# Two experts in one gather, rounded-and-rest products in gather and scatter, silu at the gate pieces

## Chip, cores and metric

One core of a Trainium2 chip runs the whole program in one launch. The metric is the device time of that core in microseconds, from the start of the program to its end; lower is better. All times here are of that core.

## What is computed

The reference is a decoder of two layers on 256 tokens of width 1024, in float32. Each layer has a token mixer (forgetting attention beside a spatial gating unit, one projection in and one out) and a channel mixer. The channel mixer of layer 0 is a dense SwiGLU of width 2816. That of layer 1 is a mixture of 8 experts of width 3584, of which each token uses two:

```python
def swiglu(h, w_gate_up, w_down, d_ff):
    gu = jnp.einsum('...d,df->...f', h, w_gate_up)
    act = jax.nn.silu(gu[..., :d_ff]) * gu[..., d_ff:]
    return jnp.einsum('...f,fd->...d', act, w_down)

def moe_swiglu(h, w_router, w_gate_up_exp, w_down_exp):
    ...
    logits = jnp.einsum('nd,de->ne', xt, w_router).astype(jnp.float32)
    top_vals, top_idx = lax.top_k(logits, TOP_K)
    top_w = jax.nn.softmax(top_vals, axis=-1)
    gates = jnp.sum(jax.nn.one_hot(top_idx, N_EXPERTS, dtype=jnp.float32) * top_w[..., None], axis=1)
    ...
    for e in range(N_EXPERTS):
        out = out + gates[:, e:e + 1] * swiglu(xt, w_gate_up_exp[e], w_down_exp[e], D_FF_EXPERT)
```

The weights are float32 and come from device memory once: 8 experts of 44 MB each are most of the 474 MB read.

## The kernel before

**Pieces.** All weights stream through in pieces of 1 MB (128 partitions by 2048 numbers). SyncE loads them in a fixed order into 6 slots of `raw` (`load`, L434 to L439); a slot is free again when `raw_used` says that its piece has been split. ScalarE (ACT) rounds a piece into `w_hi` (`write_hi`, L354 to L360), a type that TensorE multiplies in one pass; VectorE (DVE) writes the rest, piece minus rounded piece, into `w_lo` (`write_lo`, L362 to L367). There are 3 slots of `w_hi` and `w_lo` (`STAGED`), so ACT may round piece n only when TensorE has finished piece n-3 (semaphore `used`). `product` (L1275 to L1281) is three matmuls for one float32 product: rounded by rounded, rounded by rest, rest by rounded. A piece of an expert is 12 such matmuls with 512 moving columns.

**An expert.** `ffn_order` gives 7 steps of gate (2 pieces), up (2) and, one step late, down (2), 42 pieces an expert: gate(s,0), gate(s,1), up(s,0), up(s,1), down(s-1,0), down(s-1,1). `gate(s,h)` here means the kind, the step and the half. After up(s,1) the value silu(gate) times up of the step is formed on ACT and DVE (`silu`, L561; `gated`, L928), then transposed on TensorE (`act_transposed`, L1319) and split again (`act_hi`, `act_lo`). TensorE waits for `sil_ready` of the step before at gate(s,0), since both use bank 0 of PSUM.

**The order of each queue is written out by hand.** On ACT and DVE the loop over `main` splits piece j and then does what belongs behind piece j-2 (`behind`); DVE does `beside` in between. Each engine works its queue in order, so a wait holds back every later split.

**Gather and scatter.** Tokens of an expert (at most 128 in the normal case) are gathered by products with a 0/1 matrix. `gather` (L1503) multiplies `htok` (tokens by features, float32, L686 and L1101) by `pick` (L1121), 16 float32 matmuls of 128 columns into banks 6 and 7; ACT and DVE split the result into `hT_hi` and `hT_lo` (`gathered`, L692; `gathered_lo`, L1124). The gather for expert e+1 stands on TensorE behind up(6,1) of expert e. `scatter` (L1512) brings expert e's result `ye` back with 4 float32 matmuls of 512 columns whose stationary side is `pickgT`, the transposed pick matrix with the gate weight in it; it stands behind gate(0,1) of expert e+1, and `added` (L1131) adds its two halves into `yacc`. A second pass over the experts (`over`) exists for experts with more than 128 tokens; it is skipped when none has.

## Time and profile before

| What | Time before |
|---|---|
| Median of 3 runs | 1582.84 us (1581.25 to 1583.1) |
| The profiled execution's own time | 1589.06 us |
| Its span in the profile | 1587.3 us |
| Mean granted TensorE clock | 0.974 of full speed |

The profile is of one execution. PE is TensorE's matmul side, PEld its weight loads, DVE is VectorE, ACT ScalarE, POOL GpSimd, SP SyncE. Over the span PE is busy 93% of the time, DVE 81%, ACT 59%. By stages of the span: 0 to 188 us the mixer of layer 0, to 400 us the dense part, to 545 us the mixer of layer 1, to 566 us the router and the first gather, to 1574 us the eight experts, then the end. Records of matmuls overlap, so the cost of one in a row of them is the distance of their starts and not the duration in its record. A float32 matmul shows as two records.

### The profile page before, as it was taken

To read this page: it belongs to the slowest core of one execution; us is meant where nothing else is said; L and a number is where in the kernel's file an instruction comes from. 1 tells how busy PE (TensorE), PEld (TensorE's weight loads), DVE (VectorE), ACT (ScalarE), POOL (GpSimd) and SP (SyncE) were. 2 spreads that over 40 slices of the span, in tenths; PEclk is the share of its full clock that TensorE was granted. 3 is DMA by queue.
4 is the path that set the end of the run, shared out by engine and by line. 5 is a ranking of instruction groups with operands and counts; after the bars stand their busy time and mean duration, and the time that the engine had idled before them with its cause. 6 is when DMAs were issued, how large, how long until landed. Compare 5 with 4: busy or idle time off the path is not lost.

```text
span 1587.3 us, 17342 instructions
## 1 busy us (share of the span) xinstructions
PE 1478.1 (93%) x7049; PEld 1225.6 (77%) x7049; DVE 1280.4 (81%) x1020; ACT 935.4 (59%) x771; POOL 34.1 (2%) x46
## 2 busy tenths in 40 slices
PE   3897789999798889999999999999999999999996
PEld 2787668888787778878878888887887887887884
DVE  7776687884776478889888888988988888988886
ACT  1336433333436457767767767776776766776773
POOL 1000000000100100000000000000000000000000
PEclk9998899999898899999999999999999999999998
DMA  9963687876473369989989999999999998999992
GB/s 357 304 236 106 219 291 264 303 260 234 157 244 117 106 224 356 384 308 362 371 325 347 374 341 339 358 351 334 360 350 336 353 384 306 367 371 318 356 378 86
DMA packets 211800, 473.82 MB, mean 299 GB/s; under 512 B 10832, under 2 KB 15096, under 8 KB 211712
## 3 DMA queue, kind: packets, MB, share of 16 engines
q1 hardware_dynamic: 205344, 468.83, 82.6%
q10 hardware_dynamic: 6368, 3.79, 0.9%
q8 instruction: 58, 0.95, 0.2%
q14 instruction: 30, 0.25, 0.0%
HBM read 471.54 MB, written 1.05 MB: 298 GB/s over the span
## 4 chain that ended last, share of the span: by engine, by line
PE 86%; DVE 7%; issue 2%; ACT 2%; DMA 1%; ACTq 1%; POOL 1%; SPq 0%; POOLq 0%; DVEq 0%
PE ps L1279 26%; PE ps L1281 25%; PE ps L1280 25%; DVE ada_acc L846 3%; PE ps L1508 2%; PE ps L1324 2%; PE ps L1519 2%; DVE w_lo L366 1%; DMA raw<-in_w_in_dram 1%; PE ps L1426 1%; POOL rstd L784 1%; ACTq L483 0%; PE ps L1257 0%; PE ps L1486 0%; PE ps L1254 0%
## 5 line engine op out<-in xcount | busy, mean ns | idle before, releaser
L366 DVE TENSOR_TENSOR w_lo<-raw,w_hi 128x2048 fp32r<-128x2048 f32 (+1 forms) x399 | 908.2, 2281 | 140.8 <-ACT w_hi L360 138.5
L360 ACT ACTIVATE w_hi<-raw 128x2048 fp32r<-128x2048 f32 (+1 forms) x399 | 760.4, 1908 | 326.3 <-PE ps L1281 279.9
L1279 PE MATMUL ps<-w_hi,hT_hi 128*128 128x512 f32 (+1 forms) x1248 | 493.4, 395 | 19.9 <-ACT scratch L565 6.1
L1281 PE MATMUL ps<-w_hi,hT_lo 128*128 128x512 f32 (+1 forms) x1248 | 484.9, 389 | 0.0
L1280 PE MATMUL ps<-w_lo,hT_hi 128*128 128x512 f32 (+1 forms) x1248 | 484.2, 388 | 0.0
L1279 PEld LDWEIGHTS ps<-w_hi,hT_hi 128*128 128x128 f32 x1248 | 235.7, 189 | 77.3 <-issue 15.5
L1280 PEld LDWEIGHTS ps<-w_lo,hT_hi 128*128 128x128 f32 x1248 | 235.9, 189 | 48.5 <-issue 2.4
L1281 PEld LDWEIGHTS ps<-w_hi,hT_lo 128*128 128x128 f32 x1248 | 235.4, 189 | 48.9
L1279 PE MATMUL ps<-w_hi,actT_hi 128*128 128x512 f32 x536 | 215.8, 403 | 1.5 <-DVE actT_lo L938 1.5
L1281 PE MATMUL ps<-w_hi,actT_lo 128*128 128x512 f32 x536 | 209.4, 391 | 0.0
L1280 PE MATMUL ps<-w_lo,actT_hi 128*128 128x512 f32 x536 | 208.7, 389 | 0.0
L846 DVE SCALAR_TENSOR_TENSOR ada_acc<-raw,c_act,ada_acc 128x512 f32<-128x512 f32 x168 | 127.7, 760 | 6.3 <-DMA raw<-in_w_ada_dram 0.4
L1279 PEld LDWEIGHTS ps<-w_hi,actT_hi 128*128 128x128 f32 x536 | 100.8, 188 | 23.2 <-DVE actT_lo L938 4.3
L1281 PEld LDWEIGHTS ps<-w_hi,actT_lo 128*128 128x128 f32 x536 | 100.6, 188 | 22.1
L1280 PEld LDWEIGHTS ps<-w_lo,actT_hi 128*128 128x128 f32 x536 | 100.9, 188 | 19.2 <-issue 0.2
L571 ACT ACTIVATE actT_hi<-ps 128x512 fp32r<-128x512 f32 (+1 forms) x68 | 39.7, 593 | 79.6 <-PE ps L1324 79.6
L565 ACT ACTIVATE scratch<-ps 128x512 f32<-128x512 f32 (+1 forms) x68 | 39.6, 592 | 58.2 <-PE ps L1281 58.2
L938 DVE TENSOR_TENSOR actT_lo<-ps,actT_hi 128x512 fp32r<-128x512 f32 (+1 forms) x68 | 45.5, 677 | 30.4 <-ACT actT_hi L571 30.4
L1279 PE MATMUL ps<-hT_hi,w_hi 128*128 128x256 f32 x128 | 39.8, 311 | 9.2 <-DVE hT_lo L919 9.2
L784 POOL TENSOR_TENSOR rstd<-ms,neg_half 128x1 f32<-128x1 f32 (+1 forms) x22 | 17.9, 813 | 1388.9 <-DVE ms L899 1388.9
L932 DVE TENSOR_TENSOR scratch<-scratch,ps 128x512 f32<-128x512 f32 (+1 forms) x68 | 45.3, 673 | 2.7 <-ACT scratch L565 2.7
L1324 PE MATMUL ps<-ident,scratch 128*128 128x128 f32 x268 | 39.4, 272 | 2.5 <-DVE scratch L932 2.5
(179 smaller groups left out, 859.2 us busy)
## 6 DMA issues: line engine op xcount, KB each, us to landing
raw<-in_w_gate_up_exp_dram SPq DMA_DIRECT2D x224, 1024.0 KB, 6.8
raw<-in_w_down_exp_dram SPq DMA_DIRECT2D x112, 1024.0 KB, 6.9
raw<-in_w_ada_dram SPq DMA_DIRECT2D x48, 1024.0 KB, 6.4
raw<-in_w_in_dram SPq DMA_DIRECT2D x20, 1024.0 KB, 5.2
raw<-in_w_gate_up_dense_dram SPq DMA_DIRECT2D x20, 1024.0 KB, 6.6
raw<-in_w_down_dense_dram SPq DMA_DIRECT2D x11, 1024.0 KB, 5.0
raw<-in_w_out_dram SPq DMA_DIRECT2D x8, 1024.0 KB, 5.4
raw<-in_w_gate_up_dense_dram SPq DMA_DIRECT2D x4, 512.0 KB, 4.3
```

What stands on the lines that cost most here:

```text
L360: act.activation(shaped(w_hi, m % STAGED, key), shaped(raw, slot, key), ACT.Copy).then_inc(hi_ready, 1)
L366: nc.vector.tensor_tensor(shaped(w_lo, m % STAGED, key), shaped(raw, n % RAW, key), shaped(w_hi, m % STAGED, key).bitcast(F32), ALU.subtra ...
L565: a = act.activation(sil[:, b, 0:w], bank(2 * b)[:, 0:w], ACT.Silu)
L571: a = act.activation(actT_hi[:, 0:w // P, c0 + b * P:c0 + (b + 1) * P], bank(tbank(b))[:, 0:w].rearrange("p (t n) -> p t n", n=P), ACT.Copy)
L784: nc.gpsimd.tensor_tensor(rstd[:, request, tiles], ms[:, request, tiles], neg_half[:, tiles], ALU.pow).then_inc(rstd_ready, n)
L846: ins = V.scalar_tensor_tensor(acc, w[:, k, :], c_act[:, kc:kc + 1], acc, ALU.mult, ALU.add)
L932: l = V.tensor_tensor(act_t[:, b, 0:w], sil[:, b, 0:w], bank(2 * b + 1)[:, 0:w], ALU.mult)
L938: l = V.tensor_tensor(actT_lo[:, 0:w // P, c0 + b * P:c0 + (b + 1) * P], bank(tbank(b))[:, 0:w].rearrange("p (t n) -> p t n", n=P), actT_h ...
L1279: mm(dst, s_hi, m_hi, start=start, stop=False, skip_group_check=True)
L1280: mm(dst, s_hi, m_lo, start=False, stop=False, skip_group_check=True)
L1281: return mm(dst, s_lo, m_hi, start=False, stop=last, skip_group_check=True)
L1324: l = nc.tensor.transpose(bank(tbank(b))[:, t * P:(t + 1) * P], act_t[:, b, t * P:(t + 1) * P], ident[:, :])
```

## The change

1. **Gather for two experts.** `pick` has 256 columns, for experts e and e+1 with e even; `hT_hi` and `hT_lo` hold both experts' tokens side by side (they had room for 256). There are 4 gathers instead of 8. Each is cut in two halves of 4 feature blocks: behind up(6,1) and behind down(5,1) of experts 1, 3 and 5 (`GATHER_AFTER`); the first gather has both halves at once, the second into banks 2 and 3.
2. **Rounded part and rest.** The tokens are split once into `htok_hi` (ACT) and `htok_lo` (DVE), and `ye` of each expert into `ye_hi` (ACT, 1024 columns) and `ye_lo` (DVE, 1024 columns, after `ye_hi`). The 0/1 matrices are exact in the rounded type, so each product is two one-pass matmuls.
3. **The gate weight** is no longer in the pick matrix; `added` multiplies by it in the addition. One transposition of `pick` per pair, at gate(2,1) of the even expert, serves both scatters.
4. **`silu` behind gate(s,1)** instead of behind up(s,1), in the dense part and the experts; `gated` on DVE now waits itself for the products of up(s,1).
5. In the router's stretch DVE writes `w_lo` of the first two pieces before the logits instead of one, builds the pick matrices before the gate weights, and works the weights after the first gather's split.

The new tiles lie where the mixers' scratch ends its use. The diff, cut to this:

```diff
+    GATHER_AFTER = (("up", SE - 1, 1), ("down", SE - 2, 1))
+    def group(tag, e):
+        return PAIRS + e if tag == "over" else e // 2
+    def more_pairs(tag, e):
+        return tag == "exp" and e % 2 and e < E - 1
+    def block_of(tag, e):
+        return e % 2 if tag == "exp" else 0
...
 # scalar engine
-            act.wait_ge(htok_ps, 1)
-            act.activation(htok[:, 0, :], bank(0, 2), ACT.Copy).then_inc(htok_act, 1)
+            for i in range(NT):
+                act.wait_ge(htok_ps, i + 1)
+                act.activation(htok_hi[:, i, :], bank(2 * i, 2), ACT.Copy).then_inc(htok_hi_ready, 1)
...
-            def gathered(q):
-                act.wait_ge(gath_ps, q + 1)
-                for b in range(2):
-                    act.activation(slots(hT_hi, b), bank(6 + b).rearrange("p (k t) -> p k t", t=P), ACT.Copy).then_inc(hT_hi_ready, 1)
+            def gathered(g, r):
+                act.wait_ge(gath_ps, 2 * g + r + 1)
+                act.activation(slots(hT_hi, r, g), gathered_ps(r, g), ACT.Copy).then_inc(hT_hi_ready, 1)
...
-                if kind == "up" and h == 1:
+                if kind == "gate" and h == 1:
                     silu(step, 1, HALF, key)
-                    if s == SE - 1 and tag == "exp" and e < E - 1:
-                        gathered(q + 1)
+                if more_pairs(tag, e) and (kind, s, h) in GATHER_AFTER:
+                    gathered(group(tag, e) + 1, GATHER_AFTER.index((kind, s, h)))
...
                 if kind == "down" and (s, h) == (SE - 1, 1):
                     products_done(act, key)
-                    act.activation(ye[:, 0, 0:HALF], bank(4), ACT.Copy).then_inc(ye_act, 1)
+                    act.activation(ye_hi[:, :], bank(4, 2), ACT.Copy).then_inc(ye_hi_ready, 1)
...
 # vector engine
-            def gated(step, B, w):
+            def gated(step, B, w, key):
+                products_done(dve, key)
                 dve.wait_ge(sil_ready, step + 1)
...
-            write_lo(dve, main[0])
+            for key in main[:AHEAD - 1]:
+                write_lo(dve, key)
...
+            def token_lo(i):
+                dve.wait_ge(htok_hi_ready, i + 1)
+                V.tensor_tensor(htok_lo[:, i, :], bank(2 * i, 2), htok_hi[:, i, :].bitcast(F32), ALU.subtract).then_inc(htok_lo_ready, 1)
...
-                    V.tensor_tensor(yacc[:, i, :], yacc[:, i, :], bank((6, 4)[i], 2), ALU.add).then_inc(yacc_done, 1)
+                    V.scalar_tensor_tensor(yacc[:, i, :], bank((6, 4)[i], 2), gate[:, i, e:e + 1], yacc[:, i, :], ALU.mult, ALU.add).then_inc(yacc_done, 1)
...
-                    V.tensor_copy(ye[:, 0, HALF:D], bank(5)).then_inc(ye_dve, 1)
+                    dve.wait_ge(ye_hi_ready, q + 1)
+                    V.tensor_tensor(ye_lo[:, :], bank(4, 2), ye_hi[:, :].bitcast(F32), ALU.subtract).then_inc(ye_lo_ready, 1)
...
 # tensor engine
-            pe.wait_ge(htok_act, 1)
-            pe.wait_ge(htok_dve, 1)
+            pe.wait_ge(htok_lo_ready, NT)
...
+                for k in range(4):
+                    cols = slice((4 * r + k) * P, (4 * r + k + 1) * P)
                     for i in range(NT):
-                        l = mm(bank(6 + k // 4)[:, (k % 4) * P:(k % 4 + 1) * P], htok[:, i, k * P:(k + 1) * P],
-                               pick[:, i, :], start=(i == 0), stop=(i == NT - 1))
+                        mm(dst[:, k, :], htok_hi[:, i, cols], pick[:, i, 0:n], start=(i == 0 and k * n % HALF == 0), stop=False, skip_group_check=True)
+                        l = mm(dst[:, k, :], htok_lo[:, i, cols], pick[:, i, 0:n], start=False, stop=(i == NT - 1), skip_group_check=True)
...
-                        l = mm(bank((6, 4)[i] + half), pickgT[:, i * P:(i + 1) * P], ye[:, 0, half * HALF:(half + 1) * HALF],
-                               start=True, stop=True)
+                        mm(dst, back, ye_hi[:, cols], start=True, stop=False)
+                        l = mm(dst, back, ye_lo[:, cols], start=False, stop=True)
```

How the queues stand at the places that the prediction speaks of. Names in brackets are semaphores; in the changed kernel the line of `write_hi` is L382, that of `silu` L600, of `gathered` L731, of `act_hi` L606, of the `ye` copy L748.

ScalarE before, at the gather behind expert 1: the roundings are of down(5,0) and down(5,1), then down(6,0), then down(6,1), and expert 2's gate(0,0) and gate(0,1); L713 is the copy of `ye`:

```order
L360 ACTIVATE w_hi<-raw 128x2048 [waits used,landed5]
L360 ACTIVATE w_hi<-raw 128x2048 [waits used,landed0]
L565 ACTIVATE scratch<-ps 128x512 [waits act_ready,used]
L696 ACTIVATE hT_hi<-ps 128x4x128 [waits gath_ps]
L696 ACTIVATE hT_hi<-ps 128x4x128
L360 ACTIVATE w_hi<-raw 128x2048 [waits used,landed1]
L571 ACTIVATE actT_hi<-ps 128x4x128 [waits T_ps]
L360 ACTIVATE w_hi<-raw 128x2048 [waits used,landed2]
L360 ACTIVATE w_hi<-raw 128x2048 [waits used,landed3]
L360 ACTIVATE w_hi<-raw 128x2048 [waits used,landed4]
L713 ACTIVATE scratch<-ps 128x512 [waits used]
```

ScalarE in the changed kernel, the same roundings:

```order
L382 ACTIVATE w_hi<-raw 128x2048 [waits used,landed5]
L382 ACTIVATE w_hi<-raw 128x2048 [waits used,landed0]
L731 ACTIVATE hT_hi<-ps 128x1024 [waits gath_ps]
L382 ACTIVATE w_hi<-raw 128x2048 [waits used,landed1]
L606 ACTIVATE actT_hi<-ps 128x4x128 [waits T_ps]
L382 ACTIVATE w_hi<-raw 128x2048 [waits used,landed2]
L731 ACTIVATE hT_hi<-ps 128x1024 [waits gath_ps]
L382 ACTIVATE w_hi<-raw 128x2048 [waits used,landed3]
L382 ACTIVATE w_hi<-raw 128x2048 [waits used,landed4]
L748 ACTIVATE ye_hi<-ps 128x1024 [waits used]
```

The `silu` has left this stretch, and the gather's two copies stand apart, each with its own wait for `gath_ps`: the first ahead of the rounding of down(6,0), as both did, the second now ahead of that of gate(0,0).

ScalarE before, in expert 2: the roundings are of up(0,1), gate(1,0), gate(1,1), then up(1,0), up(1,1), then down(0,0):

```order
L360 ACTIVATE w_hi<-raw 128x2048 [waits used,landed0]
L360 ACTIVATE w_hi<-raw 128x2048 [waits used,landed1]
L360 ACTIVATE w_hi<-raw 128x2048 [waits used,landed2]
L565 ACTIVATE scratch<-ps 128x512 [waits act_ready,used]
L360 ACTIVATE w_hi<-raw 128x2048 [waits used,landed3]
L360 ACTIVATE w_hi<-raw 128x2048 [waits used,landed4]
L571 ACTIVATE actT_hi<-ps 128x4x128 [waits T_ps]
L360 ACTIVATE w_hi<-raw 128x2048 [waits used,landed5]
```

ScalarE in the changed kernel, the same roundings:

```order
L382 ACTIVATE w_hi<-raw 128x2048 [waits used,landed0]
L600 ACTIVATE routed<-ps 128x512 [waits act_ready,used]
L382 ACTIVATE w_hi<-raw 128x2048 [waits used,landed1]
L382 ACTIVATE w_hi<-raw 128x2048 [waits used,landed2]
L382 ACTIVATE w_hi<-raw 128x2048 [waits used,landed3]
L382 ACTIVATE w_hi<-raw 128x2048 [waits used,landed4]
L600 ACTIVATE routed<-ps 128x512 [waits act_ready,used]
L606 ACTIVATE actT_hi<-ps 128x4x128 [waits T_ps]
L382 ACTIVATE w_hi<-raw 128x2048 [waits used,landed5]
```

The first `silu` of an expert has moved ahead of the roundings of gate(1,0) and gate(1,1), and the second stands directly ahead of the transposed copy.

VectorE before, in the router's stretch, from the copy of the second half of the tokens to the slot comparisons (L1121 builds `pick`, which the gather waits for):

```order
L1101 COPY scratch<-ps 128x1024 [waits htok_ps]
L1104 TENSOR_TENSOR gate<-gate,sel 128x16 [waits gexp_ready,sel_ready]
L1105 TENSOR_REDUCE gden<-gate 128x2 [waits dve_seq]
L1106 RECIPROCAL gden<-gden 128x2 [waits dve_seq]
L1108 TENSOR_SCALAR gate<-gate,gden 128x8 [waits dve_seq]
L1108 TENSOR_SCALAR gate<-gate,gden 128x8
L1111 SCALAR_TENSOR_TENSOR posm<-ps,sel 128x16 [waits pos_ps]
L1112 TENSOR_SCALAR posm<-posm 128x16 [waits dve_seq]
L1121 TENSOR_SCALAR scratch<-scratch,posm 128x128 [waits dve_seq]
L1121 TENSOR_SCALAR scratch<-scratch,posm 128x128
L1170 TENSOR_REDUCE most<-ps 1x1
L1171 TENSOR_SCALAR wide<-most 1x1 [waits dve_seq]
```

VectorE in the changed kernel, from there to the split of the first gather:

```order
L1144 TENSOR_TENSOR htok_lo<-ps,htok_hi 128x1024 [waits htok_hi_ready]
L1149 SCALAR_TENSOR_TENSOR posm<-ps,sel 128x16 [waits pos_ps,sel_ready]
L1150 TENSOR_SCALAR posm<-posm 128x16 [waits dve_seq]
L1157 TENSOR_SCALAR pick<-routed,posm 128x128 [waits dve_seq]
L1157 TENSOR_SCALAR pick<-routed,posm 128x128 x3
L1144 TENSOR_TENSOR htok_lo<-ps,htok_hi 128x1024 [waits htok_hi_ready]
L1206 TENSOR_REDUCE most<-ps 1x1
L1207 TENSOR_SCALAR wide<-most 1x1 [waits dve_seq]
L1208 TENSOR_SCALAR wide<-ps 1x8
L388 TENSOR_TENSOR w_lo<-raw,w_hi 128x2048 [waits hi_ready]
L1163 TENSOR_TENSOR hT_lo<-ps,hT_hi 128x1024 [waits hT_hi_ready] x2
```

The five instructions on the gate weights (L1104 to L1108) have left the way to the pick matrices; one subtraction of 1024 columns stands ahead of these and one behind them, and the gather now waits for both.

## Rows read from the trace of the kernel before

**Rows 1.** The page, part 1: busy us (share of the span) xinstructions
```profile
PE 1478.1 (93%) x7049; PEld 1225.6 (77%) x7049; DVE 1280.4 (81%) x1020; ACT 935.4 (59%) x771; POOL 34.1 (2%) x46
```

**Rows 2.** Stretches: us, busy us (xinstructions) by engine, granted clock, DMA share, GB/s
```profile
545.00:575.00 30.00, 25.74 (x128) 24.08 (x129) 19.04 (x35) 13.48 (x13) 0.00 (x0) 0.75 0.31 107
827.20:953.40 126.20, 125.51 (x576) 102.43 (x575) 109.71 (x67) 89.00 (x59) 0.00 (x0) 1.00 0.96 348
841.00:931.00 90.00, 90.00 (x426) 75.00 (x425) 79.38 (x46) 64.52 (x43) 0.00 (x0) 1.00 1.00 369
```

**Rows 3.** Chain that ended last: start us, us, engine and line, count
```profile
800.94 3.57 PE ps L1508 x32
821.64 3.43 PE ps L1519 x8
830.57 0.61 ACT scratch L565
...
956.74 0.60 ACT scratch L565
...
1569.28 0.61 ACT scratch L713
```

**Rows 4.** Waits: us in total, times, longest us
```profile
PE ps L1279 <- ACT scratch L565: 6.1, 8, 1.3
...
SPq L439 <- DVE w_lo L366: 1154.2, 393, 26.2
```

**Rows 5.** Timeline of PE, layer 1, projection q: start us, us, shape, count
```profile
417.15 0.28 PE L1279 MATMUL ps<-hT_hi,w_hi 128*128 128x256 f32 x1
...
419.91 0.28 PE L1281 MATMUL ps<-hT_hi,w_lo 128*128 128x256 f32 x1
```

**Rows 6.** Timeline of PE, expert 2: up (0,1), then gate (1,0)
```profile
827.65 0.39 PE L1279 MATMUL ps<-w_hi,hT_hi 128*128 128x512 f32 x1
...
829.69 0.39 PE L1279 MATMUL ps<-w_hi,hT_hi 128*128 128x512 f32 x1
...
831.22 0.50 PE L1279 MATMUL ps<-w_hi,hT_hi 128*128 128x512 f32 x1 [0.69 <-ACT scratch L565]
```

**Rows 7.** Groups by line and form: busy us, mean ns, idle before
```profile
L366 DVE TENSOR_TENSOR w_lo<-raw,w_hi 128x2048 fp32r<-128x2048 f32 x395 | 903.3, 2292 | 140.3 <-ACT w_hi L360 138.0
...
L360 ACT ACTIVATE w_hi<-raw 128x2048 fp32r<-128x2048 f32 x395 | 756.1, 1916 | 321.9 <-PE ps L1281 275.5 <-DMA raw<-in_w_in_dram 41.0 <-DMA raw<-in_w_gate_up_dense_dram 5.3
...
L1136 DVE TENSOR_TENSOR scratch<-scratch,ps 128x1024 f32<-128x1024 f32 x16 | 18.9, 1218 | 2.6 <-PE ps L1519 2.6
...
L952 DVE SCALAR_TENSOR_TENSOR x_sb<-scratch,rstd,x_sb 128x1024 f32<-128x1024 f32 x8 | 10.3, 1284 | 1.2 <-POOL rstd L784 0.9
...
L686 ACT ACTIVATE scratch<-ps 128x1024 f32<-128x1024 f32 x1 | 1.0, 1025 | 3.9 <-PE ps L1490 3.9
```

**Rows 8.** Timeline of VectorE, dense step 0
```profile
219.07 1.29 DVE L932 TENSOR_TENSOR scratch<-scratch,ps 128x512 f32<-128x512 f32 x2 [0.41 <-ACT scratch L565]
```

**Rows 9.** Timeline from the router to the first expert
```profile
557.59 0.18 DVE L1104 TENSOR_TENSOR gate<-gate,sel 128x16 f32<-128x16 f32 x1
...
558.90 0.48 DVE L1121 TENSOR_SCALAR scratch<-scratch,posm 128x128 f32<-128x128 f32 x2
...
559.52 5.44 PE L1508 MATMUL ps<-scratch 128*128 128x128 f32 x32 [1.90 <-DVE scratch L1121]
...
566.47 0.47 PE L1279 MATMUL ps<-w_hi,hT_hi 128*128 128x512 f32 x1 [1.50 <-DVE hT_lo L1128]
...
576.92 1.28 ACT L565 ACT_TABLE_LOAD   x1
...
578.87 0.50 PE L1279 MATMUL ps<-w_hi,hT_hi 128*128 128x512 f32 x1 [1.26 <-ACT scratch L565]
```

**Rows 10.** Timeline of VectorE, expert 2: two pieces' w_lo
```profile
839.87 4.63 DVE L366 TENSOR_TENSOR w_lo<-raw,w_hi 128x2048 fp32r<-128x2048 f32 x2 [0.69 <-ACT w_hi L360]
```

**Rows 11.** Transfers into raw, 575 to 1550 us
```profile
DMA to landing us min/median/max: 4.8/6.8/9.0
```

More of the change, by code:

```diff
@@ L174, in hybrid_fox_sgu_moe @@
         KIB = 256
-        scratch = sb("scratch", [P, 58 * KIB])
+        mixers = ExitStack()
+        scratch = mixers.enter_context(nc.sbuf_tensor("scratch", [P, 58 * KIB], F32))
+        mixers.close()
+        htok_hi = sb("htok_hi", [P, NT, D], F32R)
+        htok_lo = sb("htok_lo", [P, NT, D], F32R)
+        ye_hi = sb("ye_hi", [P, D], F32R)
+        ye_lo = sb("ye_lo", [P, D], F32R)
+        pick = sb("pick", [P, NT, 2 * P], F32R)
+        pickT = sb("pickT", [P, 2, T], F32R)
+        routed = sb("routed", [P, 30 * KIB])
         def at(kib, size_kib):
@@ new lines, in _, with pick_slots @@
+            link(V.scalar_tensor_tensor(posm[:, :, :], bank(4)[:, 0:NT * E].rearrange("p (i e) -> p i e", i=NT), 1.0, sel[:, :, :], ALU.add, ALU.mult))
+            link(V.tensor_scalar(posm[:, :, :], posm[:, :, :], -1.0, None, ALU.add))
+            def pick_slots(tag, *experts):
+                places = iota[:, P:2 * P] if tag == "over" else iota[:, 0:P]
+                for i in range(NT):
+                    for b, e in enumerate(experts):
+                        l = V.tensor_scalar(pick[:, i, b * P:(b + 1) * P], places, posm[:, i, e:e + 1], None, ALU.is_equal)
+                l.then_inc(pick_ready, 1)
@@ new lines, in behind @@
+            def behind(key):
+                tag, e, kind, s, h = key
+                q = turn(tag, e)
+                step = SD + q * SE + s
+                if kind == "up" and h == 1:
+                    gated(step, 1, HALF, key)
+                if more_pairs(tag, e) and (kind, s, h) in GATHER_AFTER:
+                    gathered_lo(group(tag, e) + 1, GATHER_AFTER.index((kind, s, h)))
+                if kind == "gate" and (s, h) == (1, 1):
+                    act_lo(step - 1, 1, HALF, lambda b: 2)
+                if kind == "down" and h == 0 and s < SE - 1:
+                    act_lo(step + 1, 1, HALF, lambda b: 2, act_column(tag, s + 1))
+                if kind == "down" and (s, h) == (SE - 1, 1):
+                    dve.wait_ge(ye_hi_ready, q + 1)
+                    V.tensor_tensor(ye_lo[:, :], bank(4, 2), ye_hi[:, :].bitcast(F32), ALU.subtract).then_inc(ye_lo_ready, 1)
@@ L1107, in _ @@
             for i in range(NT):
-                V.tensor_scalar(gate[:, i, :], gate[:, i, :], gden[:, i:i + 1], None, ALU.mult)
-            dve.wait_ge(pos_ps, 1)
-            link(V.scalar_tensor_tensor(posm[:, :, :], bank(4)[:, 0:NT * E].rearrange("p (i e) -> p i e", i=NT), 1.0, sel[:, :, :], ALU.add, ALU.mult))
-            link(V.tensor_scalar(posm[:, :, :], posm[:, :, :], -1.0, None, ALU.add))
-            def pick_slots(dst, tag, e, gated_, ready):
-                places = iota[:, P:2 * P] if tag == "over" else iota[:, 0:P]
-                for i in range(NT):
-                    if gated_:
-                        l = V.tensor_scalar(dst[:, i, :], places, posm[:, i, e:e + 1], gate[:, i, e:e + 1], ALU.is_equal, ALU.mult)
-                    else:
-                        l = V.tensor_scalar(dst[:, i, :], places, posm[:, i, e:e + 1], None, ALU.is_equal)
-                l.then_inc(ready, 1)
@@ L1185, in _ @@
                 behind(key)
[L1186 removed]
+            added("exp", E - 1)
             def close(turns):
@@ L1299, in moving_weights, with ffn_piece @@
                 l.then_inc(used, 1)
-            def ffn_piece(key, B, s_first, s_last, ready=None, w=HALF):
+            def ffn_piece(key, B, s_first, s_last, ready=None, w=HALF, first=0):
                 kind, s, h = key[-3:]
```

224 lines of the change are left out of this document (115 added, 109 removed).

## Prediction

> **What bounds the kernel now.** I read the page's totals first: TensorE is busy 93% of the span, VectorE 81%, ScalarE 59% [rows 1]. Shares over a whole span mix stages, so next come the stretches. In the expert stage TensorE is busy 125.51 of 126.20 us at the full granted clock, 1.00, while VectorE has 109.71 and ScalarE 89.00; around the router and the first gather the clock is down at 0.75 and TensorE at 25.74 of 30 us [rows 2]. The chain of waits says the same: one expert follows another every 126.17 us (830.57 to 956.74), and what stands in the chain between the pieces is a gather of 3.57 us, a scatter of 3.43 us and a silu [rows 3]. Last, the list of waits. TensorE's one repeated wait in the experts is for silu, 6.1 us in 8 times. The loads wait for slots, 1154.2 us in sum, so transfers are ahead of the work and not behind it [rows 4]. Whatever leaves TensorE's queue in the expert stage is therefore worth its full length, as long as the chain that feeds it (round on ScalarE, rest on VectorE, three slots deep) and the transfers keep up.
>
> **Scatter.** Before, 4 float32 matmuls of 512 columns take 3.43 us; they show as 8 records, two passes each, longer per pass than a rounded one [rows 3]. Now there are 8 rounded matmuls. The nine starts from 827.65 to 829.69 us stand 2.04 us apart, 0.227 us each [rows 6]; 8 of them are 1.82 us, and I add 0.1 for the start of a new stationary side: 1.92. The gain is 1.51 us, seven times between experts: **10.6 us**. The eighth belongs to the end, below.
>
> **Gather.** Before, each of the seven inner gathers takes 3.57 us: 25.0. Now three pairs of halves do it, each half 16 rounded matmuls of 256 columns. Such matmuls with a changing stationary side ran in the mixer at full clock: 23 distances between 417.15 and 419.91 us, 0.12 us each [rows 5]. A half is 1.92 plus 0.1 for its start, six halves 12.1. The gain is **12.9 us**. The four transpositions of the pick matrix per two experts stay as many as they were.
>
> **Silu.** In expert 2 the matmul that should start 0.68 us after 829.69 starts at 831.22, having waited for silu: 0.85 us lost [rows 6]. This is once in each of seven experts, 6.0 us. Behind gate(s,1) the silu is done two pieces earlier, before up(0,1) ends, and the wait goes. In the first expert a table load of 1.28 us stands ahead of it and TensorE starts at 578.87 after idling 1.26 [rows 9]. There the load and the silu now stand ahead of the rounding of gate(1,0), so about 0.2 of that stays; I take 1.1 off. Together **7.1 us**. In the dense part the silu of step 0 also leaves the chain, but VectorE was busy with a `w_lo` until 0.41 us before it took over [rows 8], so only **0.4 us** comes back. What is late next there is that `w_lo`.
>
> **Router to first expert.** The gather started at 559.52 and ran 5.44 us [rows 9], longer than the 3.57 of the later ones [rows 3], as the clock is down in part of this stretch [rows 2]. Two things move its start. The gate weights' five small instructions leave the way: they lie, with the two on the positions, in the 1.3 us between 557.59 and 558.90 [rows 9], and I take 0.9 of it. Against this, two more comparisons come in (two took 0.48 [rows 9]) and the second subtraction of the tokens' rest (1.22, the form of L1136 [rows 7]), for which the gather waits. It starts some 0.8 us later. But the first expert now waits only for the first half's split: 16 matmuls, 1.9 us at full clock and 3.4 at half, then 1.02 on ScalarE and 1.22 on VectorE [rows 7], with the second half behind them on TensorE. Half the clock doubles the 0.12. From 560.3 this gives 564.5 to 566.0, where it was 566.47 [rows 9]; if the clock stays low for both halves, 567.3. I take **0.5 us** gained, within +2 and -1.
>
> **The end.** After the last piece ScalarE took a half row from 1569.28 [rows 3], while VectorE took the other. Now ScalarE takes 1024 columns (1.02) and VectorE the rest after it (1.22 [rows 7]): 1.6 us more. The scatter gives back 1.5. The two additions follow faster than one scatter half, so they stand in line, each 1.28 as a fused form (L952 [rows 7]) instead of 1.22. Net **0.3 us lost**; if the clock fell in the wait of 2.4 us it would be 1.9 more.
>
> **The feeding chain.** A plain piece takes TensorE 12 times 0.227, 2.73 us. Its `w_hi` may start when piece n-3 is done, and rounding and rest take 1.92 and 2.29 [rows 7] of the 5.46 there are: some 1 us to spare. With a silu or a transposed copy in the queue it is less: before, the two `w_lo` that follow the transposed copy run from 839.87 to 844.50 [rows 10], so the first of them is ready at 842.2, half a microsecond before its piece starts at 842.7 (48 starts of 0.227 and 0.6 for transposes and new starts on from 831.22 [rows 6]). The tightest new place is behind a gather. Count from the end of up(6,1): half gather to 2.0, down(5,0), transposes and down(5,1) to 7.9, second half to 9.9, down(6,0) and down(6,1) to 15.4, when gate(0,0) of the next expert starts. ScalarE can copy the second half at 10.1, round gate(0,0) from 11.2 to 13.1, while VectorE writes the second half's rest until 12.4, and VectorE has the piece's rest at 15.4: nothing to spare. The seven places with an addition of 2.6 us on VectorE behind a scatter of only 1.9 leave 0.3. VectorE's own work hardly changes: it loses the weighted pick (4 comparisons per two experts) and gains 0.5 per `ye`. I book **0.4 us lost**, with 0 and 7 (a microsecond at each of seven boundaries) as its ends.
>
> **Transfers.** An expert's 42 pieces are 44.0 MB. Forecast pace: 126.17 less 1.5, 1.85 and 0.85 is 122.0 us, so 361 GB/s are asked. Over 90 us without a boundary the engines delivered 369 GB/s at a share of 1.00 [rows 2], and no load took longer than 9.0 us to land, with a median of 6.8 [rows 11]. A slot is free when piece n-6 has its rest, so some 12.5 us (6 pieces of 2.8 less 1.92 and 2.29) before piece n is rounded. I cost this at nothing; that it becomes the bound is the second rival. The Trainium skill (HBM Reference, Specifications) gives an effective share of about 358 GB/s per core when both cores of a pair stream; by it an expert could not go under 123.0 us and the gain would be 8 us smaller. The 369 of this trace stands above that figure.
>
> **Sum.** 10.6 + 12.9 + 7.1 + 0.4 + 0.5 - 0.3 - 0.4 = 30.8 us off the profiled execution's 1589.06, or 1558.3; its span would be 1556.5. The runs shown have a median 6.2 us lower, so I carry the difference over: 1582.8 - 30.8 = **1552.0 us**.
>
> **Rivals.**
> *The feeding chain becomes the bound.* The second copy of each gather, `ye_hi` with its 1024 columns and the fused additions make VectorE late, and TensorE waits about a microsecond at each of seven boundaries and loses the last slack behind each silu. For it: the slack of 0 to 0.5 above, and VectorE already 87% busy [rows 2]. Against it: it has 0.44 us free per piece and catches up within two. Price 4 to 10 us, so 1556 to 1562. Chance 0.17.
> *The transfers become the bound.* If the 369 GB/s were reached only because boundaries gave time to catch up, and the whole-expert rate of 348 [rows 2] were the most there is, experts would stay at 126 us and only the entry and the dense part would gain: about 1581. Half way between the two rates, at 358, an expert takes 123 us and the kernel 1560. The landing times speak against it. Chance 0.07, nearly all for the middle.
> *The new products are not one-pass.* If `pick`, `htok_hi` and `ye_hi` were multiplied at the float32 rate, 3.57 us for 2048 columns or 1.74 ns a column [rows 3], a pair's 32 matmuls of 256 would take 14.2 us instead of two gathers' 7.1, and a scatter 6.9 instead of 3.43: 3 x 7.1 and 8 x 3.4 lost, 7.5 gained by silu, about 1624. This is slower; it decides from about 0.95 ns a column, twice what [rows 5, 6] show. The declared type is that of `w_hi`, which shows single records. Chance 0.02.
>
> **How the numbers follow.** The forecast, with chance 0.74, has its own range of 1549 to 1556 from the entry, the end and the chain. To leave out no more than 2 in 10 I take 1547 to 1563, which adds the first rival and most of the second. A measurement here tells 0.2%, some 3 us, from no change. Faster by more than that: 0.95 (forecast, first rival, most of the second); within it: 0.02; slower: 0.03.
>
> **What would show it.** Each scatter and half gather in the timeline with 1.9 to 2.1 us and one record per matmul; the wait of TensorE for silu gone from the list; the distance between the `silu` of step 0 of one expert and of the next at 120 us where no gather lies between (126.2 less 3.6, 1.5 and 0.85) and 124 where one does, 122 on average; landing times below 12 us. The forecast is wrong if TensorE shows waits for `w_lo` of over 0.5 us at the boundaries, if ScalarE waits for `raw` in the expert stage, or if the granted clock in it falls below 1.00.

## The result, and the profile after

The changed kernel takes **1547.76 us** (median of 4 runs, 1545.71 to 1551.99) against 1582.97 (1581.25 to 1588.7) of the kernel before, measured beside it: a ratio of 0.9771, 95% interval 0.9748 to 0.9794. Forecast were 1552.0 and a range of 1547 to 1563; the ratio on the 1582.84 that was given makes 1546.6, just outside the low end. The profiled execution took 1548.11 with a span of 1546.3.

The page of the changed kernel, part 1 (busy us, share of the span, instructions) answers to [rows 1]:

```profile
PE 1444.1 (93%) x6921; PEld 1210.1 (78%) x6921; DVE 1276.5 (83%) x993; ACT 938.1 (61%) x764; POOL 34.0 (2%) x46
```

Stretches of the changed kernel (us, busy us of PE, PEld, DVE, ACT, POOL with instructions, granted clock, DMA share, GB/s) answer to [rows 2]; the second is 900 us of experts:

```profile
545.00:575.00 30.00, 26.81 (x130) 23.52 (x130) 22.43 (x35) 16.72 (x14) 0.00 (x0) 0.87 0.48 170
600.00:1500.00 900.00, 900.00 (x4120) 746.49 (x4119) 807.44 (x460) 661.57 (x430) 0.00 (x0) 1.00 1.00 364
```

TensorE is busy for the whole of these 900 us. Its list of waits, from 545 us to the end (us in total, times, longest), holds three entries, none of them between pieces of the experts; silu, 6.1 us in [rows 4], is gone:

```profile
PE ps L1555 <- DVE htok_lo L1144: 2.6, 1, 2.6
PE ps L1569 <- issue: 2.4, 1, 2.4
PE ps L1321 <- DVE hT_lo L1163: 0.6, 1, 0.6
```

The timeline of TensorE (start, us, line, operands, shape) shows a half gather and a scatter. The first two lines are the first and the last of 16 matmuls, 0.12 apart; the next piece starts 1.91 after the first (before: a whole gather of 3.57 per expert [rows 3]). A scatter's 8 matmuls run from 806.41 to the piece at 808.27, 1.86 us (before 3.43):

```profile
785.64 0.28 PE L1555 MATMUL ps<-pick,htok_hi 128*128 128x256 f32 x1
...
787.43 0.28 PE L1556 MATMUL ps<-pick,htok_lo 128*128 128x256 f32 x1
...
806.41 0.40 PE L1569 MATMUL ps<-ye_hi,pickT 128*128 128x512 f32 x1
...
808.04 0.39 PE L1570 MATMUL ps<-ye_lo,pickT 128*128 128x512 f32 x1
808.27 0.39 PE L1321 MATMUL ps<-w_hi,hT_hi 128*128 128x512 f32 x1
```

Scatters now stand 123.38 and 119.86 us apart by turns, mean 121.6 (before 126.17 each).

**Where the time went.** The two spans differ by 41.0 us, more than the medians (35.2); the profiled execution of before was 6.1 us above its median. Of the 41.0, 7.1 lie ahead of the first router product, and 6.3 of these in the mixer of layer 0, which the change doesn't touch (0.2 ahead of 131 us, the rest from there to its end). Part of it is easily seen: the attention products of layer 0 start at nearly the same time, 131.25 and 131.05, and take 8.39 us in the one trace and 5.54 in the other, for the same 48 matmuls. The granted clock of 135 to 139 us was 0.50 in the first and 1.00 in the second. Lines of the timeline, of before and then of the changed kernel:

```profile
131.25 8.39 PE L1426 MATMUL ps<-scratch 128*128 128x64 f32 x48 [0.87 <-DVE scratch L1025]
```
```profile
131.05 5.54 PE L1468 MATMUL ps<-scratch 128*128 128x64 f32 x48 [0.88 <-DVE scratch L1064]
```

Over all traces of this study the first router product starts anywhere from 537.5 to 545.9 us, for one and the same kernel too (538.76 and 542.44 for the changed one). So traces are compared from that product on. There the kernel went from 1041.4 to 1007.5 us, 33.9 less: 0.2 less up to the first piece of the first expert, 35.1 less from there to the start of the last `ye`, and 1.4 more behind it. The kernels in the table are those of the experiments below. From before over e1, e6 and e2 to the changed kernel each step is one part of the change, so these steps add up to the whole by construction; e3 stands beside them.

| from the trace, us | before | e1 | e6 | e2 | e3 | changed | booked, before to changed |
|---|---|---|---|---|---|---|---|
| router product to first piece | 20.61 | 20.59 | 18.85 | 18.05 | 18.90 | 20.41 | -0.5 |
| first piece to last scatter | 1003.61 | 995.06 | 993.32 | 983.91 | 985.25 | 970.08 | -30.2 + 1.6 |
| scatter to scatter | 126.17 | 125.10 | 124.87 | 123.29 | 123.29 | 123.38 / 119.86 | 124 / 120 |
| last `ye` to the end of the span | 18.02 | | | | | 19.43 | +0.3 |

(In the kernels with the rounded scatter, e2, e3 and the changed one, the last scatter starts 1.6 us later behind the last piece, as `ye_lo` follows `ye_hi` there: the wait is 2.42 instead of 0.83. The second line of the table holds that. So e6 to e2 is 9.4 in it, and 11.0 without that wait.)

### The profile page after: what moved, and what is told of

It is laid out like the page before. It is cut to its first block, busy times and chain, and to the rows that moved or that the text cites. A ratio compares the mean times of both kernels' runs of the same rounds, so it can differ in the third digit from the quotient of the medians.

```text
span 1546.3 us, 17114 instructions
## 1 busy us (share of the span) xinstructions
PE 1444.1 (93%) x6921; PEld 1210.1 (78%) x6921; DVE 1276.5 (83%) x993; ACT 938.1 (61%) x764; POOL 34.0 (2%) x46
## 4 chain that ended last, share of the span: by engine, by line
PE 87%; DVE 7%; issue 2%; DMA 1%; ACT 1%; ACTq 1%; POOL 1%; SPq 0%; POOLq 0%; DVEq 0%
PE ps L1321 26%; PE ps L1323 26%; PE ps L1322 26%; DVE ada_acc L883 3%; PE ps L1366 2%; DVE w_lo L388 1%; DMA raw<-in_w_in_dram 1%; PE ps L1468 1%; PE ps L1569 1%; PE ps L1299 1%; POOL rstd L821 1%; PE ps L1570 1%; PE ps L1555 1%; ACTq L518 0%; PE ps L1556 0%
## 5 line engine op out<-in xcount | busy, mean ns | idle before, releaser
L382 ACT ACTIVATE w_hi<-raw 128x2048 fp32r<-128x2048 f32 (+1 forms) x399 | 760.0, 1907 | 276.6 <-PE ps L1323 234.6
L606 ACT ACTIVATE actT_hi<-ps 128x512 fp32r<-128x512 f32 (+1 forms) x68 | 39.5, 590 | 96.5 <-PE ps L1366 96.5
L600 ACT ACTIVATE routed<-ps 128x512 f32<-128x512 f32 x56 | 33.5, 599 | 40.8 <-PE ps L1323 40.8
L971 DVE TENSOR_TENSOR routed<-routed,ps 128x512 f32<-128x512 f32 x56 | 38.1, 680 | 0.0
L1322 PE MATMUL ps<-hT_lo,w_hi 128*128 128x256 f32 x128 | 37.9, 296 | 0.0
```

The source lines that it names most:

```text
L382: act.activation(shaped(w_hi, m % STAGED, key), shaped(raw, slot, key), ACT.Copy).then_inc(hi_ready, 1)
L600: a = act.activation(act_tiles(step)[0][:, b, 0:w], bank(2 * b)[:, 0:w], ACT.Silu)
L606: a = act.activation(actT_hi[:, 0:w // P, c0 + b * P:c0 + (b + 1) * P], bank(tbank(b))[:, 0:w].rearrange("p (t n) -> p t n", n=P), ACT.Copy)
L971: l = V.tensor_tensor(act_[:, b, 0:w], sil_[:, b, 0:w], bank(2 * b + 1)[:, 0:w], ALU.mult)
L1322: mm(dst, s_hi, m_lo, start=False, stop=False, skip_group_check=True)
```

## The experiments

**e1: only the silu moved.** The kernel before, with

```
-                if kind == "up" and h == 1:
+                if kind == "gate" and h == 1:
                     silu(step, 1, HALF, key)
-                    if s == SE - 1 and tag == "exp" and e < E - 1:
-                        gathered(q + 1)
+                if (kind, s, h) == ("up", SE - 1, 1) and tag == "exp" and e < E - 1:
+                    gathered(q + 1)
```

the same in the dense part, and a wait of VectorE for the up piece ahead of `gated`.

> The kernel before with one part of the change: silu behind gate(s,1), in the dense part and the experts. Theory A (the gain of the whole change is what leaves TensorE's queue, with the slow restarts behind each stop counted): seven stops of 0.98 us (from 829.69 to 833.39, where four steps of 0.68 should stand) and one of 1.54, less 0.2 that stays, so 8.2 us less than before, near 1574.6, and no wait for silu in TensorE's list; the scatter and gather keep 3.43 and 3.59. Theory B (moving silu also unloads the queue of ScalarE behind up(s,1), so that the feeding chain stops costing elsewhere): 12 us or more less. By the prediction's own term it would be 7.5 us.

Measured: 1574.31 us (1573.04 to 1580.26), 8.9 under the median of the kernel before beside it, ratio to that kernel 0.9951 [0.9932, 0.9969]; every ratio below is to the kernel before too. Scatters stand 125.10 apart, so 1.07 us came back per expert and 8.55 over all eight, where 0.85 and 7.1 were booked. One stop stays, and it is not silu's. In the timeline of e1 the matmuls at 927.38 to 927.84 are the last three of down(5,1). Piece down(6,0) begins with the one at 928.17, which starts when `actT_lo` is there (927.43 plus 0.68 is 928.11):

```profile
927.38 0.39 PE L1280 MATMUL ps<-w_hi,actT_hi 128*128 128x512 f32 x1
927.43 0.68 DVE L939 TENSOR_TENSOR actT_lo<-ps,actT_hi 128x512 fp32r<-128x512 f32 x1
...
927.84 0.39 PE L1282 MATMUL ps<-w_hi,actT_lo 128*128 128x512 f32 x1
...
928.17 0.50 PE L1280 MATMUL ps<-w_hi,actT_hi 128*128 128x512 f32 x1
```

The matmul at 928.17 should have come at 928.07. The start after it comes 0.33 later instead of 0.227. The kernel before has the same stop, with starts 0.33 and 0.34 apart around 936.59.

**e2: the old float32 gather, one expert at a time, in the changed kernel.**

```
-    GATHER_AFTER = (("up", SE - 1, 1), ("down", SE - 2, 1))
+    GATHER_AFTER = (("up", SE - 1, 1), ("up", SE - 1, 1))
-    PAIRS = E // 2
+    PAIRS = E
-        l = mm(dst[:, k, :], htok_lo[:, i, cols], pick[:, i, 0:n], ...)
+        l = mm(dst[:, k, :], htok[:, i, cols], pick[:, i, 0:n].bitcast(F32), ...)
```

> The changed kernel with the gather of the kernel before: 16 float32 matmuls of 128 columns for one expert behind up(6,1), tokens kept in float32; scatter, weight in the addition and silu stay changed. Theory A: seven gathers of 3.59 instead of six halves of 1.93, so 13.5 us slower than the changed kernel in the experts, near 1561. Theory B: with less slack in the feeding chain it is the chain that pays, and the difference is 10 or less. At the first gather it may differ by 1 us either way.

Measured: 1559.21 (1557.1 to 1565.71), 0.986 [0.9836, 0.9885], so 11.5 us over the changed kernel. In the experts it is 13.8, near the 13.5 expected. At the first gather 2.4 us come back (18.05 us from the router product to the first piece against 20.41): the gather starts 12.9 instead of 14.3 us after that product, as no rest of the tokens has to be made. A gather in the timeline of e2 takes 3.49 us to the start of the next piece, whose second start comes 0.31 later instead of 0.227; 3.58 with that:

```profile
786.07 3.73 PE L1553 MATMUL ps<-pick,htok 128*128 128x128 f32 x32
789.56 0.48 PE L1320 MATMUL ps<-w_hi,actT_hi 128*128 128x512 f32 x1
789.87 0.40 PE L1321 MATMUL ps<-w_lo,actT_hi 128*128 128x512 f32 x1
```

**e3: the gather rounded, but for one expert at a time** (`PAIRS = E`, one bank for each half, 14 halves of 16 matmuls of 128 columns).

> The changed kernel with one-pass gathers for one expert at a time: 14 halves of 16 matmuls with 128 columns instead of 6 halves with 256. It tells what pairing gives. If a matmul of 128 columns costs 0.06 us, half that of 256, a half is 1.0 us and the kernel is 2 to 4 us slower than the changed one. If each costs 0.11 us or more, as the float32 records of 128 columns did (3.57 us for 32), a half is 1.8 us and it is 13 to 14 us slower: then all of the gather's gain is in the pairing.

Measured: 1562.16 (1561.68 to 1564.84), 0.9872 [0.9856, 0.9889], which e2's interval overlaps. The timeline of e3 shows a rounded matmul of 128 columns every 0.111 us; 16 of them take 1.73 to 1.74, where the change needs 1.91 for 256 columns:

```profile
797.36 0.28 PE L1551 MATMUL ps<-pick,htok_lo 128*128 128x128 f32 x1
797.47 0.27 PE L1550 MATMUL ps<-pick,htok_hi 128*128 128x128 f32 x1
797.58 0.28 PE L1551 MATMUL ps<-pick,htok_lo 128*128 128x128 f32 x1
797.69 0.28 PE L1550 MATMUL ps<-pick,htok_hi 128*128 128x128 f32 x1
```

Two halves are 3.47, and the distance is 123.29 as with float32 (3.49). **Rounding alone gives the inner gathers nothing; the gain comes when a rounded matmul also takes twice the columns, which costs nearly the same**, so one set of 32 serves two experts. The fourth case, two experts in one float32 gather, was not run. My estimate from the traces is that it would give little: a float32 record of 512 columns stands 0.429 us from the next in the scatter of before, 0.84 ns a column, so 0.21 for 256 columns and 6.9 us for the 32 records of a pair, against twice 3.58. So pairing is not shown to be worth anything without rounding.

**e4: half the bytes.** The experts' pieces load only the first half of their rows; the other half of each slot keeps what lay in it, so the experts compute with other weights.

```
+                if key[0] == "exp":
+                    half = dst.shape[1] // 2
+                    dst, src = dst[:, 0:half], src[:, 0:half]
```

> The changed kernel, in which each piece of an expert loads only the first half of its rows (leaves out half of the experts' weights, so its output is not the reference's). Theory A: transfers cost nothing in the changed kernel, the same time within 2 us, and the landing time falls from 7.4 to about 4 us. Rival (transfers hold the experts' pace at 361 GB/s): 4 us or more faster, with the distance from scatter to scatter under 119.8 and 123.4 us.

Measured: 1550.11 (1545.89 to 1553.45), 0.9792 [0.9769, 0.9814]; scatters 123.35 and 119.86 apart, as in the changed kernel. Loads took 3.1/3.7/5.7 us to land (least, median, most), against 5.0/7.4/9.2. The stretch answers to the second one above:

```profile
600.00:1500.00 900.00, 900.00 (x4121) 746.51 (x4120) 807.50 (x460) 660.94 (x430) 0.00 (x0) 1.00 0.60 182
```

A DMA share of 1.00 at 364 GB/s was no bound. The rival of the transfers is out.

**e5: one more copy on ScalarE** behind each inner second half gather.

```
+                    if r and 0 < g < PAIRS:
+                        act.activation(tmp_e[:, 0, 0:HALF], x_sb[:, 0, 0:HALF], ACT.Copy)
```

> The changed kernel with one more ScalarE copy of 512 columns (a form that took 0.5 to 0.6 us) directly behind the copy of each inner second half gather, so ahead of the rounding of gate(0,0): 3 places. The theory on record, that there is nothing to spare behind a second half gather (ScalarE, then VectorE, have gate(0,0) ready as TensorE comes to it): the distance between scatters with a gather in it grows from 123.38 to 123.8 or 124.0, and TensorE shows three waits of about 0.5 us at gate(0,0); 1.5 us in all. Rival, that there is slack of over 0.6 us in that place: distances stay at 123.38 and 119.86 and no wait shows.

Measured: 1553.24 (one run). The distances with a gather are 123.88 to 123.92, the others 119.86 as before, 1.57 us more from the first piece to the last scatter. All three waits are where they were expected, at gate(0,0); the timeline of e5 shows the first:

```profile
805.59 0.50 PE L1323 MATMUL ps<-w_hi,hT_hi 128*128 128x512 f32 x1 [0.28 <-DVE w_lo L388]
805.93 0.40 PE L1324 MATMUL ps<-w_lo,hT_hi 128*128 128x512 f32 x1
```

So there is nothing to spare in that place, as the prediction counted, and next to nothing is missing. In the changed kernel itself the second start of gate(0,0) comes 0.27 us behind the first instead of 0.227, once behind each of the three inner second halves; from 575 us to the last piece no other start is late, except those directly behind a gather, a scatter or a transpose. The timeline of the changed kernel shows the first:

```profile
800.89 0.43 PE L1321 MATMUL ps<-w_hi,hT_hi 128*128 128x512 f32 x1
801.16 0.39 PE L1322 MATMUL ps<-w_lo,hT_hi 128*128 128x512 f32 x1
```

e5 also shows what a short stop costs: listed as 0.28, it moved the scatter by 0.50 to 0.55.

**e6: the old gather signals per half.** e1 with

```
-                act.wait_ge(gath_ps, q + 1)
+                    act.wait_ge(gath_ps, 2 * q + b + 1)
```

on ScalarE, and a signal behind each half of the gather's matmuls.

> The kernel of e1 (the kernel before with silu at the gate pieces) where the old gather signals after each of its two halves and ScalarE waits for each half separately, nothing else. Theory: the stop of 0.23 us at down(6,0) comes from both transposed copies waiting for the whole gather; it goes, the distance between scatters falls from 125.10 to 124.87, and the kernel is 1.6 us (7 x 0.23) faster than e1, at about 1572.7. What is left between this kernel and e2's 123.29 is the scatter alone, 1.57. Rival, that the stop comes with the old gather's or scatter's length: the distance stays at 125.10 and the step from e1 to e2 is all scatter.

Measured: 1570.32 (1568.64 to 1576.53), 0.9912 [0.9897, 0.9927]; distance 124.87, as expected, 0.24 under e1, 1.74 over all eight experts. The median fell by 4.0 from e1's and the trace by 3.5 from the router product on, where 1.6 were expected: another 1.74 came at the first gather, whose first half is now copied while the second runs (18.85 us from the router product to the first piece, 20.59 in e1); the changed kernel has this too, and it was in the entry's term. In e6 down(6,0) begins at 930.31, 0.23 behind the last matmul of down(5,1), as `actT_lo` is done by 929.87:

```profile
929.19 0.68 DVE L939 TENSOR_TENSOR actT_lo<-ps,actT_hi 128x512 fp32r<-128x512 f32 x1
...
930.08 0.39 PE L1282 MATMUL ps<-w_hi,actT_lo 128*128 128x512 f32 x1
...
930.31 0.39 PE L1280 MATMUL ps<-w_hi,actT_hi 128*128 128x512 f32 x1
```

Where both copies of a gather wait for its end, ScalarE comes to the rest of its queue later, and a piece that starts six microseconds behind the first copy pays (922.30 and 928.17 in e1). The changed kernel waits for each half separately anyway; what this gives at down(6,0) was part of the change and was in no term. Against e2 (123.29) 1.58 us per expert is left, which is what the scatter gives: 3.43 less 1.86, with 1.51 booked.

**e7: the end in halves.** The last expert's `ye_hi` and `ye_lo` are made in halves of 512 columns, and the last scatter is ordered by halves:

```
+            for half in range(2):
+                pe.wait_ge(ye_hi_half, half + 1)
+                mm(bank(6 + half), back[0], ye_hi[:, cols[half]], start=True, stop=False)
+            for half in range(2):
+                pe.wait_ge(ye_lo_half, half + 1)
...
```

and behind each half's rest the other three products that it allows.

> The changed kernel with the last expert's ye copied and rounded in halves (ScalarE and VectorE each twice 512 columns), and the last scatter in the order of the halves. Theory: the wait of 2.42 us before the last scatter falls to about 1 us, and with it the granted clock of 0.50 in which the 8 matmuls ran (pitch 0.43) does not come: from the end of the last piece to the end of the last addition 7.3 us become 5.2 to 6.2, and the kernel is 1 to 2.2 us faster than the changed kernel. Rival, that the clock falls whatever the length of the wait: only the 0.8 us or so of the shorter wait come back. Nothing else moves.

Measured: 1546.07 (1544.19 to 1550.17), 0.9759 [0.9745, 0.9772]. From the start of `ye_hi` to the end of the last addition it takes 5.09 us (1530.94 to 1536.03), where the changed kernel takes 7.34 and the kernel before 5.73. In the changed kernel's timeline the last scatter reads so; after a wait of 2.42 the matmuls stand 0.43 apart, at half the clock (1529 to 1531: 0.55), twice the 0.23 of the scatter at 806.41:

```profile
1526.87 1.02 ACT L748 ACTIVATE ye_hi<-ps 128x1024 fp32r<-128x1024 f32 x1 [5.79 <-PE ps L1323]
1527.92 1.23 DVE L1202 TENSOR_TENSOR ye_lo<-ps,ye_hi 128x1024 fp32r<-128x1024 f32 x1 [4.51 <-ACT ye_hi L748]
...
1529.25 0.77 PE L1569 MATMUL ps<-ye_hi,pickT 128*128 128x512 f32 x1 [2.42 <-issue]
...
1529.81 0.63 PE L1570 MATMUL ps<-ye_lo,pickT 128*128 128x512 f32 x1
...
1530.24 0.63 PE L1569 MATMUL ps<-ye_hi,pickT 128*128 128x512 f32 x1
...
1532.92 1.28 DVE L1171 SCALAR_TENSOR_TENSOR routed<-ps,gate,routed 128x1024 f32<-128x1024 f32 x1 [0.30 <-PE ps L1570]
```

In e7 the wait is 0.78, and from the third on the matmuls stand 0.23 apart again. By medians e7 is 1.7 us under the changed kernel, and the intervals overlap.

**e10: no idle time ahead of the last scatter.** The changed kernel with

```
+            for _ in range(11):
+                mm(bank(3), pickT[:, 1, 0:P], htok_hi[:, 0, 0:HALF], start=True, stop=True)
             scatter("exp", E - 1)
```

> The changed kernel with 11 rounded matmuls of 512 columns, whose result nobody reads, directly ahead of the last scatter: TensorE works (2.5 us) where it waited 2.42 us for ye. Theory: the clock of the last scatter falls because TensorE has been idle ahead of it; without the idle time the 8 matmuls run 0.227 apart and the first addition starts 0.8 us earlier after ye_lo, the last ends 1.4 to 1.6 us earlier (7.34 us from the start of ye_hi to the end of the last addition become 5.7 to 6.0). Rival, that the fall at that place has another cause: the 8 matmuls still run 0.43 apart.

Measured: 1546.9 (one run). The eleven fill the wait and the scatter's matmuls stand 0.23 apart; `ye_hi` to the end of the last addition is 6.06 us (1526.76 to 1532.82), 1.28 less than in the changed kernel:

```profile
1526.57 2.70 PE L1609 MATMUL ps<-htok_hi,pickT 128*128 128x512 f32 x11
...
1529.15 0.47 PE L1569 MATMUL ps<-ye_hi,pickT 128*128 128x512 f32 x1
...
1529.46 0.39 PE L1570 MATMUL ps<-ye_lo,pickT 128*128 128x512 f32 x1
```

That fits the theory but doesn't settle it. In other traces the same wait of 2.42 us had no such effect: with it the last scatter ran wholly at half the clock in the changed kernel and again in e11, for part of its length in e3 and e4, and at the full clock in e2, e5 and e9. Without it (0.83 in before, e1 and e6, 0.78 in e7, e8 and e12, none in e10) it never did. So the fall was seen only behind the long wait, in 4 traces of 7, and what decides it in a given run stays open. e7's 2.25 us are about 1.0 where the clock doesn't fall (6.05 in e2 and e5 against 5.09).

**e8: the first gather starts earlier.** e7, and the first half gather waits only for the rest of the first half of the tokens, with the four products of the second rest last:

```
-            pe.wait_ge(htok_lo_ready, NT)
+            pe.wait_ge(htok_hi_ready, NT)
+            pe.wait_ge(htok_lo_ready, 1)
```

> The kernel of e7 where also the first half gather no longer waits for the rest of the second half of the tokens: it starts once the pick matrix is there, and takes the four products with that rest last. Theory: the first gather starts about 1.2 us earlier, TensorE waits less ahead of it, and 0.8 to 1.4 us come off ahead of the first expert, so 1.8 to 3.4 us against the changed kernel, about 1544 to 1546. Rival, that VectorE's copies behind it (pick matrix, rests, in one queue) set the start of the first piece: no more than 0.3 us gained at this end.

Measured: 1544.26 (1542.83 to 1547.04), 0.9754 [0.974, 0.9768]. TensorE waits 1.55 us for `pick` instead of 2.60 for `htok_lo`, and from the first router product to the first piece it takes 18.70 us instead of 20.41, 1.7 where up to 1.4 were expected. The timeline of e8:

```profile
550.80 0.36 PE L1570 MATMUL ps<-pick,htok_hi 128*128 128x256 f32 x1 [1.55 <-DVE pick L1164]
...
552.72 1.05 PE L1576 MATMUL ps<-pick,htok_lo 128*128 128x256 f32 x4
...
556.24 0.47 PE L1335 MATMUL ps<-w_hi,hT_hi 128*128 128x512 f32 x1
```

Some of the 1.7 is the clock: the first matmuls of this gather run about 0.12 us apart, those of the changed kernel 0.21. In e12, the same kernel again, the stretch takes 19.14 us, 1.2 less than in e11.

**e9: the silu put back** in the changed kernel (e1's edit the other way).

> The changed kernel with the silu put back behind the second up piece of each step, the place that it had in the kernel before; new gather and scatter stay. Theory: the parts add up, and the stop that e1 took away comes back at the same size: distances between scatters of 124.4 to 124.5 and 120.9 to 121.0 (123.38 and 119.86 plus 1.07), and 7.5 to 8.6 us on the changed kernel's time. Rival, that it costs more here, since the second half gather's copy on ScalarE stands close to a silu: over 1.5 us per expert.

Measured: 1560.82 (1557.48 to 1562.57), 0.9845 [0.9818, 0.9873]; distances 124.41 and 120.84, so 1.03 and 0.98 per expert, and 8.33 from the first piece to the last scatter. The list of waits has silu's line again:

```profile
PE ps L1321 <- ACT routed L600: 6.1, 8, 1.3
```

The parts add up: what silu gives in the experts doesn't depend on the other two. By medians e9 lies 12.4 us over e11, which ran beside it, more than expected; in the traces e9's router product comes 3.5 us later (545.9 and 542.4), and the rest of that excess stays unexplained. The stop is listed at 0.69 in an inner expert [rows 6] and costs 0.98 to 1.07 (e1 and e9). The dense part can be read here too, since this trace has the clock of before up to there: from TensorE's restart after a wait for `w_lo` to the transposes that wait for the gated product of step 0 it takes 14.60 us in before (205.81 to 220.41) and 14.65 in e9, against 14.11 in e6, where the silu is moved (205.51 to 219.62): 0.5 us.

**e11 and e12: the changed kernel and e8's again, on one chip.**

> The changed kernel again, on the same chip and beside the next kernel, to give the ratio between the two: 1547 to 1549 us, distances of 123.38 and 119.86.

> The kernel of e8 again, beside the changed kernel. Its two places measured 2.25 us (end) and 1.7 us (first gather) in the traces, so 3.5 to 4.5 us under e11 where the clock at the end falls in e11 as before; 1543 to 1545 us.

Measured: 1548.47 (1547.12 to 1551.95), 0.9772 [0.975, 0.9793], and 1548.29 (1545.3 to 1551.31), 0.9766 [0.9744, 0.9788]. The expected 3.5 to 4.5 us don't show in these medians. In the traces the two stand 1007.8 and 1004.1 us from the first router product to the end, 3.7 apart, but e12's router product came at 545.2 and e11's at 542.4. All runs together, the 9 of the changed kernel have a median of 1548.1 and the 10 of e8's form 1546.0. So its two edits shorten their stretches, and that it beats the changed kernel as a whole is likely and not shown; both beat the kernel before.

## Why the prediction was off, step by step

The direction, the likeliest case and the mechanisms that it named held, but one was missing, and **the sum was too small**, by 3.5 us from the router on. The median fell by 35.2 where 30.8 were booked, which put the time, taken by the ratio, 0.4 us under the range. The steps that failed are the term for silu (7.1, measured 8.55), the term for the gather (12.9, measured 13.8) and the stop at down(6,0), which no term held (1.74).

| term | booked | measured | from |
|---|---|---|---|
| silu in the experts | 7.1 | 8.55 | e1 (8.33 in e9) |
| gather in pairs | 12.9 | 13.8 | e2 against the changed kernel |
| scatter, seven times | 10.6 | 11.0 | e6 to e2 |
| stop at down(6,0) | not booked | 1.74 | e1 to e6 |
| feeding chain | -0.4 | 0.0 | no wait in 900 us; 3 starts 0.03 late |
| **experts** | **30.2** | **35.1** | |
| dense part | 0.4 | 0.5 | e6, e9 |
| router to first expert | 0.5 | 0.2 | the traces |
| the end | -0.3 | -1.4 | the traces; half the clock in this run |

- **The silu step failed in its size.** It took the start at 831.22 less 0.68 after 829.69 [rows 6] and stopped there. The matmul behind a stop sees its successor start 0.11 us late as well (831.22 to 831.56 instead of 0.227), and the pieces around it lose a little more. That is 0.2 us in each of seven experts.
- **The step on the gather's signal was missing.** The prediction looked for waits that the change adds behind a gather and not for one that it removes. The list of waits gives no line for this stop, as it delays its matmul by only 0.11 us; only starts further apart than 0.227 show it.
- Gather and scatter were sized from [rows 5, 6] with 0.1 us added for each start. That start costs 0.05 or less: 1.91 and 1.86 instead of 2.02 and 1.92. This makes 0.7 of the 0.9 us at the gather and all 0.4 at the scatter.
- **The feeding chain** was counted right at its tightest place (nothing to spare; e5 turns each added half microsecond into a wait), and 0.1 us in all was lost there, so the 0.4 booked was 0.3 too much. The rival at 0.17 fell: no wait for `w_lo` in the experts.
- **The transfers** cost nothing, as booked, with an expert at 121.6 us on average. The Trainium skill (HBM Reference, Specifications) gives about 358 GB/s as the effective share of a core when both of a pair stream. This trace, with one core at work, held 364 for 900 us, and e4 shows that time did not hang on it. The rival at 0.07 fell.
- **The new products** are one-pass: one record per matmul, 0.12 and 0.23 apart. The slower rival at 0.02 fell.
- **The entry** gave 0.2 instead of 0.5: the first gather started at 553.07, 14.3 us after the first router product (before 13.7), and its first half ran with matmuls 0.213 apart, at half the clock, before the clock rose. Between its bounds of +2 and -1 the term held.
- **The end** lost 1.4 us in this trace, because the clock fell behind the wait. From the start of the `ye` copy to the end of the last addition it takes 5.73 us in before and 6.06 in e10, where the clock stays up: 0.3 lost, as booked. The fall cost 1.3 more, where the prediction's other value was 1.9. That it came here and not in e2 is chance as far as is known; without it the sum would have been off by more.
- The forecast's own range, 1549 to 1556, allowed for the entry, the end and the chain and nothing for the three large terms, each sized from starts read to 0.01 us. All three were low, by 0.4 to 1.5: silu because it left out the slow restart behind a stop, the other two because they charged each start of a new stationary side 0.1 us.

## What to carry to other kernels

Price a stop by the distance between fixed points an iteration apart, not by its listed idle time: here 0.28 us listed cost 0.5, and 0.69 cost 1.0. Before trusting a sum of parts, add up the starts in one iteration that are further apart than usual (here 0.227 us); what no term explains (here 0.23 us per expert at a piece nobody waits long for) is a term that is missing. Measure a new number format at the width at which it will run: here it gave nothing at 128 columns and nearly half at 512, and it pays in the gather only together with twice the columns. And split a producer's signal as finely as its consumers can use it.

## What was not expected of the hardware

- Rounded matmuls with a changing stationary side cost 0.11 us for 128 columns and 0.12 for 256, and 0.227 for 512. A float32 gather took 3.49 us for 16 matmuls of 128 columns (e2) and the rounded one 3.47 for the 32 that replace them (e3); a float32 scatter took 3.43 for 4 of 512 columns and the rounded one 1.86 for 8.
- The attention stretch of layer 0 ran at a granted clock of 0.50 or 1.00 from one run to the next with the same work ahead of it; one and the same kernel reached its first router product at 537.5 us in e8 and at 545.2 in e12. The last scatter, too, ran at either clock after one and the same wait of 2.42 us.
